# The first three weight chunks on ScalarE's DMA queue instead of SyncE's, in a hybrid attention layer on eight cores

**Trace summary.** How to read it: one execution, slowest core, us unless ns; L and a number is a source line. 1 busy time by engine, 2 the same in 40 slices (tenths; PEclk the granted TensorE clock), 3 DMA queues, 4 the chain that set the end, 5 groups by cost and what they waited for, 6 DMA issues and landing times.

```text
span 318.7 us, 4881 instructions; the slowest of 8 cores (316.6 to 318.7 us)
## 1 busy us (share of the span) xinstructions
PE 304.0 (95%) x1825; PEld 267.6 (84%) x1825; DVE 234.1 (73%) x443; ACT 208.1 (65%) x353; POOL 11.8 (4%) x28
## 2 busy tenths in 40 slices
PE   8689999999999999999999999999999999998992
PEld 6689988889988888888999999889999888777681
DVE  3679944658978867989687858667654557898993
ACT  3689838554554655866864666798745568898833
POOL 1020500000000010000000100000001000000000
PEclk9799999999999999999999999999999999999997
DMA  7859794200301241233513471603460905989911
GB/s 180 292 148 285 181 254 137 68 0 0 121 20 61 70 130 47 74 125 100 156 56 87 120 194 26 193 0 84 124 186 11 229 31 135 298 259 302 287 39 66
DMA packets 16232, 41.24 MB, mean 129 GB/s; under 512 B 1601, under 2 KB 7777, under 8 KB 16082
## 3 DMA queue, kind: packets, MB, share of 16 engines
q1 hardware_dynamic: 14976, 37.23, 40.1%
q0 software_dynamic: 1232, 3.72, 4.6%
q10 hardware_dynamic: 2, 0.00, 0.0%
HBM read 40.42 MB, written 0.52 MB: 128 GB/s over the span
## 4 chain that ended last, share of the span: by engine, by line
PE 75%; DVE 13%; ACT 7%; DMA 2%; issue 2%; SPq 0%; ACTq 0%; DVEq 0%
PE ps L562 19%; PE ps L564 18%; PE ps L563 18%; PE ps L741 5%; PE ps L772 5%; DVE wl L1017 3%; PE ps L728 3%; PE ps L729 3%; DMA raw<-in_w_chunks 2%; DVE xl L1017 2%; PE ps L582 2%; DVE pt L1230 2%; ACT ka L868 1%; ACT wh L837 1%; DVE prob L1224 1%
## 5 line engine op out<-in xcount | busy, mean ns | idle before, releaser
L562 PE MATMUL ps<-wh,xh 128*128 128x256 f32 (+1 forms) x224 | 71.2, 318 | 3.8 <-DVE xl L1168 2.7
L563 PE MATMUL ps<-wl,xh 128*128 128x256 f32 (+1 forms) x224 | 70.0, 312 | 0.0
L564 PE MATMUL ps<-wh,xl 128*128 128x256 f32 (+1 forms) x224 | 69.9, 312 | 0.0
L1017 DVE TENSOR_TENSOR wl<-raw,wh 128x1024 fp32r<-128x1024 f32 x48 | 58.2, 1218 | 10.8 <-ACT wh L837 10.6
L837 ACT ACTIVATE wh<-raw 128x1024 fp32r<-128x1024 f32 x48 | 49.9, 1053 | 19.0 <-PE ps L564 11.8
L562 PE MATMUL ps<-xh,wh 128*128 128x512 f32 (+2 forms) x136 | 52.4, 385 | 0.2 <-DVE wl L1017 0.2
L564 PE MATMUL ps<-xh,wl 128*128 128x512 f32 (+2 forms) x136 | 51.4, 378 | 0.0
L563 PE MATMUL ps<-xl,wh 128*128 128x512 f32 (+2 forms) x136 | 51.3, 377 | 0.0
L562 PEld LDWEIGHTS ps<-wh,xh 128*128 128x128 f32 x224 | 43.2, 193 | 6.4 <-DVE xl L1168 2.9
L564 PEld LDWEIGHTS ps<-wh,xl 128*128 128x128 f32 x224 | 43.2, 193 | 2.3
L563 PEld LDWEIGHTS ps<-wl,xh 128*128 128x128 f32 x224 | 43.2, 193 | 2.0
(11 more groups left out here) (213 smaller groups left out, 464.1 us busy)
## 6 DMA issues: line engine op xcount, KB each, us to landing
raw<-in_w_chunks SPq DMA_DIRECT2D x50, 512.0 KB, 4.8
xt<-in_x SPq DMA_DIRECT2D x8, 512.0 KB, 6.6
over_h<-in_w_chunks SPq DMA_DIRECT2D x6, 512.0 KB, 7.2
over_l<-in_w_chunks SPq DMA_DIRECT2D x6, 512.0 KB, 7.6
w<-in_w POOLq DMA_DIRECT2D x1, 1024.0 KB, 10.4
table<-in_tab_slc POOLq DMA_DIRECT2D x1, 512.0 KB, 5.3
table<-in_tab_dil POOLq DMA_DIRECT2D x1, 512.0 KB, 5.8
x_own<-in_x POOLq DMA_DIRECT2D x1, 512.0 KB, 4.7
```

Of the source, the lines that this page charges most:

```text
L562: nc.tensor.matmul(dst, lh, rh, start=first, stop=False, skip_group_check=True)
L563: nc.tensor.matmul(dst, lh, rl, start=False, stop=False, skip_group_check=True)
L564: return nc.tensor.matmul(dst, ll, rh, start=False, stop=last, skip_group_check=True)
L1017: nc.vector.tensor_tensor(low, given, high.bitcast(f32), ALU.subtract).then_inc(s_wl, 1)
```

**Old kernel.**

- median of 3 runs: 320.57 us (320.43 to 321.49)
- the profiled execution's own time: 320.53 us
- its span, slowest core (all cores): 318.7 us (316.6 to 318.7)
- TensorE matmul, busy: 304.0 us, 95%
- VectorE, busy: 234.1 us, 73%
- ScalarE, busy: 208.1 us, 65%
- SyncE's queue: 37.23 MB
- ScalarE's queue: 2 packets

**Reference program.**

```python
def reference(x, norm_g, w_in, ..., final_g):
    xn = rmsnorm(x, norm_g[0])
    h = x + hybrid_layer(xn, w_in[0], ...)
    return rmsnorm(h, final_g)

def hybrid_layer(xn, w_in, ...):
    proj = jnp.einsum('bsd,dc->bsc', xn, w_in)
    q_n, kv_n, g_n, z_n, qkv_d, z_d, mg = jnp.split(proj, offs, axis=-1)
    o_nsa = nsa_attention(...) * jax.nn.silu(z_n)
    o_dil = dilated_attention(...) * jax.nn.silu(z_d)
    merged = (sigmoid(mg[:, :, 0]) * (o_nsa @ w_br_nsa)
              + sigmoid(mg[:, :, 1]) * (o_dil @ w_br_dil))
    return merged @ w_out
```

**Patch.** SyncE leaves chunks 0, 1 and 2 out of its list and issues the eight token tiles and the chunks from 3 on. ScalarE issues chunks 0, 1 and 2 right behind the norm row, before its first activation. The chunks go to the same raw buffers and signal the same semaphores.

```diff
                 for word in LOADS:
                     n = int(word[1:])
+                    if word[0] == "w" and n < NRAW:
+
+                        continue
                     if word[0] == "w":
                         load_chunk(n)
                         continue
...
                 act.dma_start(norm_gb[0:1, :], norm_g.rearrange("(o d) -> o d", o=1)).then_inc(s_g, 16)
+                for c in range(NRAW):
+                    act.dma_start(loaded(c), w_chunks[c].rearrange("p (i c) -> p i c", c=QUARTER)).then_inc(s_raw[RAW[c]], 16)
 
                 act.wait_ge(s_warm, 1)
```

**Predicted.** The first weight chunk was taken to bound the kernel's head. A split 0.6 us sooner plus 0.4 us of TensorE clock gave 1.0 us, so 320.57 less 1.0 is 319.6 us, between 318.2 and 321.3.

**Outcome.** The edit cost 0.72% of the run time.

The change made the kernel slower: 323.52 us as the median of ten executions (322.57 to 324.34), against 320.95 us for the kernel before, run beside it on the same chip (320.43 to 323.01). The ratio is 1.0072, 95% interval 1.0054 to 1.0091, which is 2.3 us of 320.95 (0.0072 times 320.95); the two medians are 2.57 us apart. The profiled execution took 322.57 us, the lowest of the ten, and its slowest cores 320.6 us. Busy time moved little (TensorE 303.7 to 305.1 us over the cores, 303.4 to 304.2 before): most of the loss is waiting.

A forecast was written before the change was run, and what follows sets the result against it.

The forecast's parts named there:

- the first chunk bounds the head: Kernel head: the first weight chunk lands 7.14 us after issue at 1.26; ScalarE splits the tokens only at about 10.4 us.
- The step that failed: First chunk's landing: off its place behind the tokens and sharing the transfer engines with them, it should land at 6 to 7 us.
- The gain of 0.6 us at the split: ScalarE's split of the turned tokens: waiting for tokens rather than weights, it starts about 0.6 us sooner.
- 2.3 us of slack: Token side at the head: the first tile lands about 1.4 us later, at 5.6, inside about 2.3 us of slack.
- The three issues cost ScalarE nothing: ScalarE before the first tile: three issues of about 0.47 us, 1.4 in all, fit its idle time until 4.21; nothing lost.
- TensorE would idle less and win back 0.4 us of clock: Twelve matmuls after the split, about 2.5 us at granted clock 0.50: half could return, counted at a third, 0.4 us.
- A lead at the head would reach the end: Token tiles follow in a chain behind the head, so the 1.0 us lead was expected to reach the end.
- The way to slower that was named: Third chunk competes with the first two token tiles; split starts a microsecond later, 321.6 us; chance of slower 0.20.

**Why the prediction was wrong.**

The prediction was 319.6 us, 1.0 us faster; the kernel became 2.3 us slower (ratio 1.0072, 1.0054 to 1.0091).

The main cause: with the chunks on a second queue, the first weight chunk, which ScalarE must round before it splits the first tile, no longer had the transfer engines to itself after token tile 0. From 4 to 10 us ScalarE's queue moved 0.73 MB and SyncE's 0.75 on the slowest core, so that half of the bytes were those of tiles 1 and 2, and over the cores the chunk was ready at 9.4 to 11.1 us instead of 6.8 to 8.5, 2.0 us later in the median. With the first chunk still on ScalarE's queue but tiles 1 and 2 put in line behind it, the kernel took 319.99 us against 320.23 for the kernel before (ratio 0.9991, 0.9975 to 1.0008). With no second queue at all, and the chunk merely put behind tile 1, it took 323.08 us (ratio 1.0075, 1.0054 to 1.0096). So it is the place in the line that costs, not the queue.

Point by point:

- That the first chunk bounds the head: right for the slowest core. ScalarE takes the first chunk before it splits tile 0, and the chunk's landing started the chain on six of the eight cores before the change (on cores 3 and 7 the spreading of the norm row and the normalization that reads it ended later) and on all eight after it.
- The step that failed is the one that had the chunk land "at 6 to 7 us" because the change "removes the chunk's place behind the tokens". Before, only tile 0 stood ahead of it, and no sum stood behind the 6 to 7. The step shared the engines between the chunk and tile 0 and stopped there: it did not ask what SyncE issues next once the chunks are out of its list. That is tiles 1 and 2, at once, and both ran beside the chunk. The chunk landed at 9.4 to 11.1 us. The gain of 0.6 us at the split hung on this landing; it also did not follow from its own terms, as 2.3 us of slack less 1.4 us of delay for tile 0 leaves 0.9.
- The page "DMA: Bandwidth & Descriptors" of the Trainium skill states, in the section "Queues, rings and completion order", that each transfer engine goes round the queues that have work for it. By that rule two busy queues would share; the trace agrees from 4 us on, with its 0.73 MB beside 0.75; before 4 us, though the chunk was issued at 1.37, its queue had moved 2 packets beside 0.66 MB on the slowest core.
- Tile 0 would land later, but within 2.3 us of slack: it held up nothing, but the slack was read from one core. Before the change the split of tile 0 began 2.3 us after the tile's transposes on core 1, and 0.2 to 1.0 us after them on the other seven, less than the 1.4 us of delay that was forecast. Tile 0's square sum began at 4.3 to 6.6 us, after 4.2 to 5.7 (0.4 us later in the median), and it was the late chunk that left room for this.
- The three issues cost ScalarE nothing: right. They took 1.4 to 2.0 us over the cores, and ScalarE then still waited for the chunk, 4.22 us on the slowest core.
- TensorE would idle less and win back 0.4 us of clock: the opposite. It waited 4.21 us on the slowest core (2.72 on the slowest core before) and then ran its first twelve matmuls 0.21 us apart at a granted clock of 0.50. In the stretch of 14 to 18 us six of the eight cores showed a granted clock of 0.50 to 0.70; before, only one was under 1.00 there, at 0.90. From the split of tile 0 to that of tile 1 the six took 5.6 to 6.5 us, the two at full clock 5.14 and 5.15, as seven of the eight cores had before. That fits the 2.6 us in place of 2.0 from tile 1 on; that the clock makes up all of that 0.6 us was not tried by itself. The clock looks like a second part of the loss, and it goes with the late chunk: with the chunk merely put behind tile 1 on SyncE's queue, the chunk came 1.2 us later, six cores fell below 1.00 again, and the delay had grown to 2.0 us at tile 1; with tiles 1 and 2 put in line behind the chunk on ScalarE's queue, no core fell below 1.00 from 8 to 18 us.
- A lead at the head would reach the end: there was no lead, but the delay did reach it. It was 2.6 us at the splits of the last two tiles (36 to 40 us) and 2.35 in the span.
- The way to slower that was named is that the third chunk, now early, pushes back the first two token tiles, at 321.6 us. With the third chunk back in its old place the kernel still took 323.47 us, and with the first chunk alone on ScalarE's queue 323.36. The early extra bytes are not the cause. That the kernel became slower at all was given a chance of 0.20, but for this other reason.

The delay of the chunk could not be undone by moving the wait. With tile 1 held back until tile 0 had landed, the chunk came at 6.6 to 8.2 us again, but tile 1 then came behind three chunks, its square sum started at 12.4 to 13.7 us (9.7 to 11.4 before), and the kernel took 323.80 us. With the first chunk alone put back on SyncE's queue behind tile 0, the second chunk shared with it and with tile 1, and the kernel took 322.92 us. The order of before, tile 0, chunk, tile 1, chunk, is the order in which the engines need the data, and one line keeps it.

**What to carry to other kernels.**

In these runs the transfers of one queue came in the order in which they were issued (before the change, tile 0's square sum began at 4.2 to 5.7 us, the chunk behind it was rounded at 6.8 to 8.5, and tile 1 was in by 9.7 to 11.4), and a second queue that was full at the same time took about half of the bytes (0.75 MB beside 0.73) from what the kernel waited for. Before moving a load to another queue, list what each queue will have in flight until that load lands, the transfers that move up behind it included, and count all of those bytes. No run here shows a second queue helping: with the loads behind tile 0 kept in the order of need on ScalarE's queue, the kernel came out level with the one before (ratio 0.9991, 0.9975 to 1.0008).

**What the runs showed of the hardware.**

On the slowest core the second queue did not start beside the first. The chunk was issued at 1.37 us, yet only 2 packets, the norm row, had moved on its queue by 4 us, while 0.66 MB had moved on the other; even tile 1 had a start before it. With tiles 1 and 2 taken off SyncE's queue and put behind the chunk, the chunk's queue moved 0.20 MB on that core between 3 and 4 us, beside 0.16 MB on SyncE's; with the change it had moved nothing there, beside 0.36.

The clock did not follow the length of TensorE's wait alone. Core 1 of the changed kernel waited 3.02 us for its first product and stayed at 1.00 from 14 to 18 us; core 4 waited 4.21 us and ran at 0.50. Core 1 of the kernel before had waited only 2.72 us and was at 0.50 from 12 to 14 us. The stretch of 14 to 18 us of the changed kernel, core 1 and then core 4:

```profile
14.00:18.00 4.00, 2.95 (x22) 2.59 (x22) 3.40 (x5) 2.32 (x5) 0.00 (x0) 1.00 0.34 131
...
14.00:18.00 4.00, 4.00 (x21) 4.00 (x20) 2.58 (x3) 1.22 (x2) 0.00 (x0) 0.50 0.47 146
```

The transfers also have a hole near 5 us, in the kernel before too. There, in forty slices of 0.75 us over the first 30 us of core 1, the eighth slice (5.25 to 6.0 us) moved 5 GB/s:

```profile
GB/s 0 0 82 339 377 360 218 5 153 208 246 240 388 421 344 169 306 322 306 235 273 213 284 76 33 0 0 33 218 328 208 213 104 279 229 272 215 251 305 350
```

What causes it stays open. It falls while the first chunk is on its way; but core 4, which has it too (11 GB/s in the same slice), had the chunk at 6.9 us and core 1 at 8.4, so it does not by itself set the landing.
